# The last of 32 experts: hidden weights in contraction quarters, scatter weights made early, closing blocks in column halves

## The edit

For the last expert alone:

- the second contraction half of w1 and w3 comes in four transfers of 1 MB, two for each quarter, and TensorE works quarter by quarter; the scatter of the expert before stands between the halves and between the quarters;
- the scatter weights are made at the start of the item into columns of their own, not at its end, and `tail` waits for them only behind the first two `second`;
- each closing block of 512 columns is held as two column halves of 256 on partitions 0 to 63 and 64 to 127. The two contraction parts of the same f lie in the same group of 32 partitions and accumulate in PSUM. The gate product is 128x256, not 128x512; the scatter has four matmuls of 64 rows by 256 columns, not two of 128 by 512; an addition covers 256 columns of both token blocks, and the squares of a block wait for both additions.

```diff
@@ SyncE: transfers of an expert
-                for j in parts:
+                for j in range(2) if last_item else parts:
                     sp.wait_ge(chunk_used, n * 6 + (j - 5))
                     w13(j, e)
+                if last_item:
+                    for kk in range(2):
+                        for m in range(2):
+                            sp.wait_ge(chunk_used, n * 6 + (m - 3))
+                            sp.dma_start(slot_512(2 + m)[:, 4 * kk:4 * kk + 4, :],
+                                         w13_v[m][:, e, 8 + 4 * kk:12 + 4 * kk, :].rearrange("p o k n -> p (o k) n")
+                                         ).then_inc(tail_w13[kk], 16)
@@ TensorE
+            def last_hidden(kk):
+
+                pe.wait_ge(tail_w13[kk], 32)
+                for k in range(4 * kk, 4 * kk + 4):
+                    for m in range(2):
+                        for f in range(2):
+                            g = CAP * (2 * m + f)
+                            last = mm(h_ps[g:g + CAP, 0:DE // 2], xe[:, 8 + k, :],
+                                      slot_512(2 + m)[:, k, f * (DE // 2):(f + 1) * (DE // 2)], start=False, stop=k == 7)
+                        if k == 7:
+                            last.then_inc(chunk_used, 1)
@@ tail
                 pe.wait_ge(gT_ready, n + 1)
-                pe.wait_ge(comb_ready, n + 1)
-                pe.wait_ge(added, n * 4)
...
                     pe.wait_ge(tail_in[q], 32)
-                    for f in range(2):
-                        for k in range(2):
-                            g = CAP * (2 * f + k)
-                            last = mm(tail_y_ps[q % 2][g:g + CAP, :], ggT[:, 2 * k + f, :], tail_w2[q][:, f, k, :],
-                                      start=True, stop=True)
+                    for k in range(2):
+                        for f in range(2):
+                            for c_ in range(2):
+                                g, col = CAP * (2 * c_ + f), c_ * 256
+                                last = mm(tail_y_ps[q % 2][g:g + CAP, 0:256], ggT[:, 2 * k + f, :],
+                                          tail_w2[q][:, f, k, col:col + 256], start=k == 0, stop=k == 1)
                     last.then_inc(tail_y, 1)
 
                 second(0)
                 second(1)
+                pe.wait_ge(comb_ready, n + 1)
+                pe.wait_ge(added, n * 4)
...
                     for b in range(NB):
-                        mm(tail_ps[q][b][:, :], comb[:, b * P:(b + 1) * P], tail_yg[q % 2], start=True,
-                           stop=True).then_inc(tail_sum, 1)
+                        for c_ in range(2):
+                            rows = slice(64 * c_, 64 * c_ + 64)
+                            last = mm(tail_ps[q][c_][:, b * 256:b * 256 + 256], tail_comb[rows, b * P:(b + 1) * P],
+                                      tail_yg[q % 2][rows, 0:256], start=True, stop=True)
+                            if b == 1:
+                                last.then_inc(tail_sum, 1)
@@ item on TensorE
                 hidden(n, (0,))
-                add_up(n - 1, (0,) if last_item else range(NB))
-                hidden(n, (1,))
                 if last_item:
+                    add_up(n - 1, (0,))
+                    last_hidden(0)
                     add_up(n - 1, (1,))
+                    last_hidden(1)
                 else:
+                    add_up(n - 1)
+                    hidden(n, (1,))
                     gather(n + 1)
@@ squares on ScalarE
-                    act.wait_ge(tail_added, NB * q + b + 1)
+                    act.wait_ge(tail_added, NB * q + NB)
@@ item on VectorE
-                if not last_item:
+                if last_item:
+                    weights_of(n, (tail_comb, tail_comb2))
+                else:
                     pick_slots(n + 1)
                 gate_answers(n - 1)
-                if last_item:
-                    add_pair(n - 1, 0)
-                    add_pair(n - 1, 1)
-                    gated(n)
-                    add_pair(n - 1, 2)
-                    add_pair(n - 1, 3)
-                else:
-                    add_answers(n - 1)
-                    gated(n)
+                add_answers(n - 1)
+                gated(n)
+                if not last_item:
                     make_xe(n + 1)
-                weights_of(n)
+                    weights_of(n)
@@ closing blocks on VectorE
-                v.tensor_tensor(tail_yg[q % 2], tail_y_ps[q % 2][:, :], gate_all[:, q * 512:(q + 1) * 512],
+                v.tensor_tensor(tail_yg[q % 2][:, 0:256], tail_y_ps[q % 2][:, 0:256], gate_all[:, q * 256:(q + 1) * 256],
                                 ALU.mult).then_inc(tail_gated, 1)
...
-                for b in range(NB):
-                    dve.wait_ge(tail_sum, NB * q + b + 1)
-                    v.tensor_tensor(xs[:, b, cols], xs[:, b, cols], tail_ps[q][b][:, :], ALU.add).then_inc(tail_added, 1)
+                for c_ in range(2):
+                    dve.wait_ge(tail_sum, NB * q + c_ + 1)
+                    piece = xs[:, :, q * 512 + c_ * 256:q * 512 + c_ * 256 + 256]
+                    v.tensor_tensor(piece, piece, tail_ps[q][c_][:, :].rearrange("p (b n) -> p b n", b=NB),
+                                    ALU.add).then_inc(tail_added, 1)
```

More of the change, by code:

```diff
@@ L284, in build @@
         tail_yg = [yg, buf_g[:, 12 * 512:13 * 512]]
+        tail_comb = buf_g[:, 13 * 512:13 * 512 + T]
+        tail_comb2 = buf_g[:, 13 * 512 + T:14 * 512]
         tail_w2 = [ring[:, 4 + q // 2, (q % 2) * D:(q % 2 + 1) * D].rearrange("p (f k n) -> p f k n", f=2, k=2)
@@ L414, in build @@
         tail_in = [sem(f"tail_in{q}") for q in range(QS)]
+        tail_w13 = [sem(f"tail_w13_{kk}") for kk in range(2)]
         tail_y = sem("tail_y")
@@ L995, in _, with hidden @@
             mm(ada_ps[0][0:E, 0:1], both[:, 1, :], ones[:, 0:1], start=False, stop=True).then_inc(counts_ps, 1)
-            def hidden(n, halves=(0, 1), turns=0):
+            def last_hidden(kk):
[8 more added lines that the diff above has]
+                            last.then_inc(chunk_used, 1)
+            def hidden(n, halves=(0, 1)):
                 if halves[0] == 0:
@@ L1783, in gate_answers, with weights_of @@
                 v.tensor_tensor(yg, y_ps[:, :], gate_f, ALU.mult).then_inc(yg_ready, 1)
-            def weights_of(n):
+            def weights_of(n, combs=(comb, comb2)):
                 v.tensor_tensor(key_col[:], lane[:], key_tab[:, bass.ds(n, 1)], ALU.add).then_inc(comb_step, 1)
                 dve.wait_ge(comb_step, n * 3 + 1)
[L1789 to L1792, removed]
+                for q in range(2):
+                    v.scalar_tensor_tensor(out=combs[q], in0=keys[:, q, :], scalar=key_col[:, 0:1], in1=keys[:, 2 + q, :],
+                                           op0=ALU.is_equal, op1=ALU.mult).then_inc(comb_step, 1)
                 dve.wait_ge(comb_step, n * 3 + 3)
-                v.tensor_tensor(comb, comb, comb2, ALU.add).then_inc(comb_ready, 1)
+                v.tensor_tensor(combs[0], combs[0], combs[1], ALU.add).then_inc(comb_ready, 1)
             def add_pair(n, j):
@@ L1831, in _ @@
             for q in range(QS):
-                last = v.tensor_copy(gate_all[:, q * 512:(q + 1) * 512], add_ps[q][:, :])
+                for c_ in range(2):
+                    rows = slice(64 * c_, 64 * c_ + 64)
+                    last = v.tensor_copy(gate_all[rows, q * 256:(q + 1) * 256], add_ps[q][rows, c_ * 256:c_ * 256 + 256])
             last.then_inc(gate_all_ready, 1)
```

## The program it belongs to

```python
def block_ffn(rows, e):                      # rows: the tokens routed to expert e
    xb = hf[rows]
    return (jax.nn.silu(xb @ w1[e]) * (xb @ w3[e])) @ w2[e]   # w1, w3: 2048x512, w2: 512x2048

y = segment_sum(y_rows * row_w[:, None], row_tok, num_segments=n)
x = x + gate_f[:, None, :] * y
return rmsnorm(x, norm_final_w)
```

## Where the time went without the edit

| | us |
|---|---|
| three runs, median (range) | 1513.27 (1512.37 to 1513.86) |
| the profiled execution: its time | 1512.36 |
| its span in the trace | 1510.6 |
| busy: TensorE matmuls | 1125.9 (75%) |
| busy: VectorE | 734.8 (49%) |
| busy: ScalarE | 259.6 (17%) |

### One profiled run, no edit

One profiled execution on the slowest core, in us unless ns is written; L12 is line 12 of the kernel. 1 busy time (PEld: TensorE's weight loads), 2 busy tenths in 40 slices (PEclk: granted clock), 3 DMA queues, 4 the chain that ended last, 5 costly groups with the idle time before them and its releaser, 6 DMA issues.

```text
span 1510.6 us, 24176 instructions
## 1 busy us (share of the span) xinstructions
PE 1125.9 (75%) x10098; PEld 726.3 (48%) x10098; DVE 734.8 (49%) x1121; ACT 259.6 (17%) x419; POOL 14.8 (1%) x35
## 2 busy tenths in 40 slices
PE   5798999999998998666556646656665665566465
PEld 2478999999996884232222212322222322222221
DVE  1317887878977956623323323332332233233225
ACT  2315444534443440000000000000000000000002
POOL 2000100000000000000000000000000000000000
PEclk8799999999999999778978888887888789788888
DMA  9999998999999988999999999999999999999994
GB/s 365 400 406 340 352 321 320 325 346 340 336 343 346 376 351 339 429 428 428 427 430 428 427 429 429 427 429 429 429 428 429 430 427 429 429 427 430 427 424 163
DMA packets 113470, 589.79 MB, mean 390 GB/s; under 512 B 8564, under 2 KB 54644, under 8 KB 80136
## 3 DMA queue, kind: packets, MB, share of 16 engines
q1 hardware_dynamic: 111816, 585.51, 95.8%
q10 hardware_dynamic: 1600, 3.51, 0.6%
HBM read 586.58 MB, written 2.41 MB: 390 GB/s over the span
## 4 chain that ended last, share of the span: by engine, by line
DMA 50%; PE 43%; SPq 3%; DVE 2%; issue 1%; ACT 1%; DVEq 0%; ACTq 0%
DMA ring<-in_w 46%; PE bank L1013 12%; PE bank L806 11%; PE bank L817 8%; PE bank L828 5%; DMA ring<-in_w_ada 3%; PE bank L726 1%; DMA ring<-in_w_out 1%; SPq L594 1%; PE bank L715 1%; SPq L537 1%; DMA ring<-in_w_in 1%; PE bank L1083 1%; PE bank L913 0%; SPq L509 0%
## 5 line engine op out<-in xcount | busy, mean ns | idle before, releaser
L1013 PE MATMUL bank<-ring,c_route 128*32 128x256 f32 x4032 | 316.2, 483 | 232.6 <-DMA ring<-in_w 221.5
L1802 DVE TENSOR_TENSOR xs<-xs,bank 128x512 f32<-128x512 f32 x248 | 153.7, 682 | 428.3 <-PE bank L1107 428.3
L1013 PEld LDWEIGHTS bank<-ring,c_route 128*32 128x32 f32 x4032 | 164.4, 138 | 407.2 <-issue 366.3
L1413 DVE TENSOR_TENSOR w_lo<-ring,w_hi 128x1024 fp32r<-128x1024 f32 x136 | 166.2, 1223 | 66.0 <-ACT w_hi L1173 65.5
L1173 ACT CAST w_hi<-ring 128x1024 fp32r<-128x1024 f32 x136 | 142.2, 1049 | 232.7 <-PE bank L806 101.3
L1461 DVE SCALAR_TENSOR_TENSOR ring<-ring,c_act 128x1024 f32<-128x1024 f32 x120 | 153.4, 1278 | 6.5 <-DMA ring<-in_w_ada 6.5
L1341 ACT ACTIVATE buf_a<-bank 64x256 f32<-64x256 f32 x32 | 12.1, 377 | 839.3 <-PE bank L1013 839.3
L806 PE MATMUL bank<-h_hi,w_hi 128*128 128x256 f32 x512 | 148.6, 290 | 8.3 <-DVE h_lo L1433 8.3
L806 PE MATMUL bank<-h_lo,w_hi 128*128 128x256 f32 x512 | 146.7, 286 | 0.0
L806 PE MATMUL bank<-h_hi,w_lo 128*128 128x256 f32 x512 | 146.6, 286 | 0.0
L1107 PE MATMUL bank<-buf_a 32*128 32x512 f32 x496 | 73.8, 665 | 80.6 <-DVE xs L1802 77.0
(11 more groups left out here) (286 smaller groups left out, 1022.9 us busy)
## 6 DMA issues: line engine op xcount, KB each, us to landing
ring<-in_w SPq DMA_DIRECT2D x188, 2048.0 KB, 22.9
ring<-in_w_ada SPq DMA_DIRECT2D x32, 2048.0 KB, 8.4
ring<-in_w_in SPq DMA_DIRECT2D x88, 512.0 KB, 6.9
ring<-in_w_ada SPq DMA_DIRECT2D x32, 1024.0 KB, 15.5
ring<-in_w_out SPq DMA_DIRECT2D x8, 2048.0 KB, 10.7
ring<-in_w_in SPq DMA_DIRECT2D x8, 1024.0 KB, 17.2
buf_g<-in_w_in SPq DMA_DIRECT2D x4, 1024.0 KB, 15.6
buf_g<-in_w SPq DMA_DIRECT2D x2, 2048.0 KB, 12.5
```

The source lines that it names most:

```text
L1013: last = mm(h_ps[g:g + CAP, 0:DE // 2], xe[:, 8 * hf + k, :], w[m][:, k, f * (DE // 2):(f + 1) * (DE // 2)], start=hf == 0 and k == 0, sto ...
L1413: v.tensor_tensor(split_part(w_lo, t), quarter(t), split_part(w_hi, t), ALU.subtract).then_inc(w_lo_ready, 1)
L1802: last = v.tensor_tensor(piece, piece, add_ps[(2 * j + half) % 4][:, :], ALU.add)
```

## A guess before measuring

The prediction took the end to be bound by the weight stream, then a serial chain behind it. It summed savings of 2.6 + 3.4 + 0.5 = 6.5 us to reach 1506.8 us, range 1504.8 to 1509.3.

## Timing with the edit

Change in run time: -0.66%.

| | us |
|---|---|
| after, median of 4 runs (range) | 1503.16 (1502.9 to 1504.5) |
| before, median of 4 runs beside them (range) | 1513.57 (1512.37 to 1514.47) |
| ratio after to before (95% interval) | 0.9934 (0.992 to 0.9948) |
| the profiled execution after: time, span | 1502.9, 1501.1 |

A forecast was written before the change was run, and what follows sets the result against it.

The forecast's parts named there:

- the main mechanism: Last expert: less work behind the last hidden weights' landing, and VectorE's scatter weights and additions done earlier; closing matmuls near 1480.0, not 1486.0.
- the closing blocks: Behind the closing matmuls: scatter with 64 rows halves 1.98 us per block, but VectorE sets the pace; 0.5 us gained.
- the end behind them: From the reduction of the squares to the kernel's end: the prediction has no term for it.
- The last quarter: Last hidden half: only half of 64 matmul records stays behind the last landing, saving half of 5.20 us, 2.6 us.
- the way to the closing products: Between ScalarE's copy and the closing matmuls: early scatter weights and early additions take out 3.39 us, summed as 3.4.
- two means, early weights and early additions: Before the closing matmuls: scatter weights made ahead and additions done before the last landing counts, together taking out 3.39 us.
- in the shadow of the chain: Scatter for the expert before, ahead of the last hidden half: its 1.14 us already runs inside the chain's shadow.
- a landing of w2 after 1480 us: At the closing matmuls: if the second projection's weights land after 1480, their stream sets the start and the gain is smaller.
- Four such savings: In the closing blocks: VectorE saves about 0.3 us in each of four gate products, now 0.69 us.
- The forecast's way to the other side: Weight stream: four smaller quarter transfers bring the last hidden weights some 8 us later, ending at about 1515 us.

## Review

### Why the prediction was off

The direction and the main mechanism held: 6.5 us were forecast, and 8.66 us were measured in the stretch that the change touches, from the first hidden matmul of the last expert to the end, in one profiled execution of each kernel; the medians differ by 10.4 us. The closing products below are the matmuls with w2 (`second` in `tail`), the landing is the arrival of the last hidden weights. **The main cause of the gain is that TensorE's closing products no longer wait behind VectorE's additions for the expert before and its scatter weights, and so no longer start cold, at the lower of TensorE's two clocks.** That alone, made in the kernel before by making the weights early and waiting for them and the additions only behind the first two products, brought 4.17 us of the 8.66 (ratio 0.997, 0.9959 to 0.998): the products started 3.12 us earlier, and the part behind them was 1.01 us shorter.

**The steps that failed are the closing blocks, put at 0.5 us and measured at 1.69, and the end behind them, put at nothing and measured at 0.90.** The last quarter was put 0.67 us too low as well, but most of that was taken back by a landing 0.51 us later. So the closing products started 6.07 us earlier where 6.0 were forecast, and that agreement is partly luck. Added up, 1.19 for the closing blocks, 0.90 for the end and 0.67 for the quarter, less 0.51 for the landing and 0.09 for the way to the closing products, make the 2.16 us between 6.5 and 8.66.

- **The way from the last hidden matmul to the closing products, forecast 3.4 us shorter, was 3.31 shorter.** It went from 5.38 to 2.07 us, and the gap behind ScalarE's copy closed as forecast. But the forecast named two means, early weights and early additions, as one, and one is enough: with the weights made late again in the changed kernel the end moved by 0.04 us, since the scatter between the quarters had already brought the additions out of the way. Nor did the scatter for the expert before run in the shadow of the chain, as the forecast had it: the chain of the kernel before goes through it (1.08 us from 1480.65 us) to these additions.
- **The last quarter, forecast 2.6 us, was 3.27.** The step taken was half of the time for half of the records. But the 5.20 us of the half were no uniform rate: the granted clock was 0.50 (1.2 GHz) for the first 2.55 us. At 1.00 (2.4 GHz) the same 64 records take 3.66 us, measured twice: in the kernel before with 16 matmuls ahead of them whose sums are not used, and in the changed kernel with TensorE made to wait for both quarters. So the clock brought 1.54 us and the count 1.73 (3.66 to 1.93). The Trainium skill ("TensorE: Matmul & The Clock Gate", Part 1: The HAM clock gate) says that the slow clock is the default state and activity releases it; the trace agrees, with 0.50 after 4.17 us of idleness and 1.00 behind the 16 matmuls.
- **Not all of that reaches the end, as w2 now binds.** The prediction named a landing of w2 after 1480 us as what would take from the gain, and this came: the second closing product waits for its weights to 1480.53 us, and the chain that ended last runs through this landing and no longer through the last quarter. The first two products take 2.48 us from start to end, against 1.93 where they do not wait, so it cost 0.55 us. For the same reason, with TensorE made to wait for both quarters, the closing products started 1.48 us later and the end of the kernel came only 1.02 us later.
- **The closing blocks, forecast 0.5 us, were 1.69.** The start was left out: before, it was cold (the first two products took 3.30 us at a clock of 0.58). In the changed kernel with whole blocks of 512 columns put back, where these products ran at 1.00, the part took 14.30 us against 15.12, so 0.82 us are the start. The column halves bring the other 0.87, all of it between VectorE's first addition of a closing block and the reduction of the squares (10.72 us with whole blocks, 9.85 with halves). That VectorE sets the pace there was judged rightly: scatter went from 1.98 to 1.13 us a block, but the weighing (VectorE's product with the weight of the last norm) of the second block follows that of the first after 2.85 us instead of 3.12, about what the gate product lost (0.68 to 0.42). Four such savings, as the forecast counted them, are 1.2 us, and it took 0.7 off, in part for the squares that wait for both additions; from the last weighing to the reduction 0.11 us were given back (1.33 to 1.44). The Trainium skill ("TensorEngine Tiling (Array Packing)", PSUM Bottleneck) says that tiling speeds up the matmuls, but not the emptying of PSUM, which may then bind; the trace agrees, as VectorE, which empties PSUM in the gate products and additions, shows no idle time from the first addition to the reduction.
- **The end, put at nothing, was 0.90 us shorter.** With the four additional copies for the gate layout one instruction packet comes ahead of the last stores and not among them. With nothing but four copies split in two, the kernel before showed the same: 9.45 to 8.58 us from the reduction to the end. Its time did not show this (ratio 0.9993, 0.9984 to 1.0003), so the 0.90 rests on the traces, where it stands in all eight kernels.
- **The landing did not suffer from smaller transfers.** The forecast's way to the other side, a landing some 8 us later, did not come. The weights landed 11.14 us after the last expert's first hidden matmul, against 10.63; the kernel before with only its copies split, and its transfers whole, stood at 11.05, so most of this is spread.
- **What is left.** The medians differ by 10.4 us, by the interval of the ratio 7.9 to 12.1, and the stretch where the change acts by 8.66. Profiled executions start their experts at 564.8 to 568.8 us, which the change does not touch. The other 1.7 us, and the 4.1 us between the medians of the changed kernel and of the one where TensorE waits for both quarters, where the traces show 1.02, are not explained here.

### What to carry to other kernels

Before halving a matmul stretch in a sum, read its granted clock: a stretch that follows an idle gap has two prices, and work placed in the gap changes the price of what follows. In a serial end, list what each engine still owes when the last weights land, and move it ahead of the landing; if two moves do the same, pay for one. Count the first and the last block of a pipeline apart from the steady ones. When a wait is gone, look up which transfer the chain runs through next.

### What the runs showed of the hardware

- Four instructions more on VectorE moved one instruction packet of 0.01 MB from inside the stores to ahead of them, and the end of the kernel with it by 0.9 us (9.41 to 9.45 us from the reduction to the end in the four kernels without them, 8.55 to 8.65 in the four with; the longest store landed after 5.3 us in the former and 4.4 to 4.5 in the latter). That the packet slows the stores is inferred from this. The Trainium skill ("Runtime: NRT & Kernel Launch", Instruction fetch mechanics) says that instructions are fetched ahead in order in blocks of 16 KiB; the trace agrees in that the packet comes at a place that shifts with the instructions before it, but not in the size: this queue's 13 packets hold 0.11 MB over the span, some 8 KB each.
- Keeping TensorE busy ahead of one stretch did not help the next: behind 3.70 us without a matmul the granted clock was 0.50 again, and 0.77 us of the 1.54 won were given back.
